# A decoder layer on 8 cores: decay products later, small loads apart, norms 3 to 7 on two engines, the output projection block by block

## The chip, the cores and the metric

One Trainium2 chip, all 8 NeuronCores, one launch. No core talks to another: core c takes half s = c % 2 of prompt sequence c // 2 (1,024 positions) and 16 of the 128 sample rows. The time is device microseconds of the slowest core, in three runs of the kernel before.

## The reference

One layer in float32. Each row of x is normed (root mean square), then projected to q, k, v, a gate, two numbers per head (decay and beta) and a pooling input.

```python
h = _rmsnorm(x, norm_pre_mix)
proj = h @ w_in
# conv of width 4 + SiLU on q, k, v; l2norm of q and k
beta = sigmoid(b_in); g = -exp(a_log) * softplus(a_in + dt_bias)
o_a, s_new = core(q, k, v, g, beta, s0)        # gated delta rule, 8 heads x 128, chunks
o_a = _rmsnorm(o_a) * silu(gate)
# pooling: windows 2, 4, 8, 16, mean minus token, a 256 x 256 map per group, scale
mix = concatenate([o_a, o_b]) @ w_out
x = x + _rmsnorm(mix, norm_post_mix)
hm = _rmsnorm(x, norm_pre_mlp)
ff = square(relu(hm @ w_up)) @ w_down
x = x + _rmsnorm(ff, norm_post_mlp)
```

Model width 2,048, MLP width 8,192. The outputs are both y, the delta-rule states and the last rows for conv and pooling.

## The kernel before

**Tiling.** Features lie on the partitions, positions along the free axis. A core first works through the preceding 1,024 positions (half 0; zeros when its own half is the first), of which only k, v and the decays matter, then through its own 1,040 rows (half 1). Positions come in three blocks of up to 347 columns (`BLK`). A weight unit is 1 MB of bfloat16 (256 output columns, or 512 of the down projection), cast from float32 by a load that GpSimd's queue issues (`load`, L1548) into one of four buffers `wbuf`; unit i waits until unit i - 4 has been read.

**First part.** `tables` lists projection blocks k = 0, 1, 2, ... (`FB`): 16 matmuls of 128 x 128 against up to 347 columns (L737), in four quarters q. Blocks 0 to 23 read units 0 to 3, position block by position block (0 to 7, 8 to 15, 16 to 23), and need 3, 6 and 8 scaled tiles of x. A conv block is then copied from PSUM with the first tap (ScalarE, L1386), gets three taps (VectorE, L999), a tanh (ScalarE, L1389) and the product of both (VectorE, L985), and goes to DRAM (SyncE's queue, L1720). `schedule` writes one order for all engines by hand and by a planner with fixed costs: projection quarters (`F`), the recurrences of head group 0 and 1 (`L`, from block 24 and 45 on; L771 to L835 on TensorE, L1168 on VectorE), and, at places fixed in `pre` and `norm_at`, the norms.

**Norms.** `N` g (half 0, g = 0 to 7, 128 positions) and `NM` g (half 1, 130) have three steps: square on ScalarE (L1327); column sums by 16 matmuls with ones (L655), Ln and Exp on ScalarE (L1339, L1341); the scale. In half 0 the scale is 16 VectorE operations (L958), in half 1 a GpSimd product with the root (L1653) and a VectorE product with the weight (L962). `AB` is the decay product: 16 matmuls of a scaled tile against `wab` (L668), right behind its scale; its first instance waits for both small loads of GpSimd's queue (`w_c` 32: `wab` and the pooling weights `wpl`, which stand behind the four weight units). `SC` and `SCS` turn its sums into decays and beta (L972 to L976, L1359 to L1362), `SG` sums decays along a chunk (L678 to L680). Each engine runs its own part of the order strictly in turn.

**Output projection.** 8 units of two features each: `OUT` has 48 groups (16 matmuls, L869) in the order unit, feature, position block, in five PSUM banks. ScalarE copies each group out and squares it (L1502, L1503); 48 matmuls with ones (L895) sum the squares. Then, per position block: mean square (VectorE, L1220), Ln and Exp (ScalarE, L1492, L1494), the scale in place (`mid_scale`, L1228, 16 operations), x added by GpSimd (L1666; x tiles by SyncE's queue, L1792), squares in pairs by ScalarE (L1515), 16 matmuls with ones (`mid_ss`, L912), mean square and root again, and the second scale into `hT` (`mid_h`, L1238). The sum x + norm is stored to DRAM (`y_mid`, L1796, L1798).

**MLP.** 24 `UP` groups of the first eight-feature slab go position block by position block and need `mid_h` of their block (`z_h`); relu on ScalarE (L1509), square on VectorE (L1256). All later up and down groups alternate by slabs (L869), 576 groups with the first.

## Time and profile before

| what | value |
|---|---|
| three runs, median (lowest to highest) | 2366.64 us (2364.41 to 2393.77) |
| profiled execution: its time, its span | 2365.15 us, 2363.5 us |
| spans of the 8 cores | 2349.8 to 2363.5 us |
| TensorE matmul busy | 1914.0 us, 81% |
| VectorE, ScalarE, GpSimd busy | 1115.8, 710.2, 595.5 us |

The span is that of core 0, the slowest. Matmul is PE in the rows, weight load PEld, VectorE DVE, ScalarE ACT, GpSimd POOL; SPq and POOLq are the DMA issues of a queue. Busy shares are averages over stages with different limits, so the stages are read one by one.

### The profile page before, as it was taken

How to read it: one execution, taken by the hardware profiler on the slowest of the kernel's cores; microseconds unless marked ns; L12 is line 12 of the kernel's file. 1: busy time of each engine (PE TensorE's matmuls, PEld its weight loads, DVE VectorE, ACT ScalarE, POOL GpSimd, SP SyncE). 2: the span in 40 equal slices, each digit the busy share in tenths (PEclk: the TensorE clock that was granted, in tenths of full speed). 3: DMA queues.
4: the chain of work that ended last, by engine and by line, in shares of the span. 5: the costliest groups of instructions: out<-in, count | busy, mean ns of one | idle time of the engine just before them, and what ended most of it. 6: DMA issues, size and time to landing. Idle time of an engine off the chain costs nothing.

```text
span 2363.5 us, 41575 instructions; the slowest of 8 cores (2349.8 to 2363.5 us)
## 1 busy us (share of the span) xinstructions
PE 1914.0 (81%) x14370; PEld 1282.7 (54%) x14370; DVE 1115.8 (47%) x2089; ACT 710.2 (30%) x1475; POOL 595.5 (25%) x660
## 2 busy tenths in 40 slices
PE   1665557788787778775979759999999999999994
PEld 1333335555555555443956436666666666666662
DVE  2555556677747775675110373333333323232357
ACT  1433455665445553443123322101001010101021
POOL 1003443644155535452100250202020202010011
PEclk9787779999999999997569879999999999999997
DMA  9224322113333233124213477454545454444636
GB/s 200 66 57 106 85 50 59 32 37 68 74 62 67 51 73 61 32 50 124 83 46 72 96 179 157 90 108 90 108 92 110 96 112 94 98 81 72 146 73 179
DMA packets 142264, 208.76 MB, mean 88 GB/s; under 512 B 47696, under 2 KB 122704, under 8 KB 127184
## 3 DMA queue, kind: packets, MB, share of 16 engines
q0 software_dynamic: 15584, 105.45, 25.2%
q1 hardware_dynamic: 126480, 100.65, 15.1%
q8 instruction: 125, 2.05, 0.4%
q14 instruction: 75, 0.61, 0.1%
HBM read 274.56 MB, written 38.27 MB: 132 GB/s over the span
## 4 chain that ended last, share of the span: by engine, by line
PE 62%; DVE 16%; issue 9%; ACT 6%; DMA 4%; POOL 2%; DVEq 1%; ACTq 0%; SPq 0%; POOLq 0%
PE pb L869 42%; PE pb L737 8%; PE pb L835 4%; DVE arena L999 4%; PE pb L723 2%; DMA wpl<-w_pool 2%; DVE arena L1168 2%; DVE arena L1228 1%; DVE arena L1292 1%; DVE arena L1017 1%; PE pb L771 1%; DVE hT L1238 1%; DVE hT L958 1%; DVE arena L985 1%; ACT arena L1389 1%
## 5 line engine op out<-in xcount | busy, mean ns | idle before, releaser
L869 PE MATMUL pb<-hT,wbuf 128*128 128x347 bf16 (+1 forms) x3840 | 577.3, 313 | 28.3 <-DVE hT L1238 26.9
L869 PEld LDWEIGHTS pb<-hT,wbuf 128*128 128x128 bf16 x3840 | 377.9, 98 | 224.5 <-issue 29.5
L869 PE MATMUL pb<-arena,wbuf 128*128 128x347 bf16 (+1 forms) x3072 | 468.3, 313 | 0.0
L869 PEld LDWEIGHTS pb<-arena,wbuf 128*128 128x128 bf16 x3072 | 300.3, 98 | 155.7
L737 PE MATMUL pb<-arena,wbuf 128*128 128x350 bf16 (+5 forms) x1920 | 336.4, 319 | 28.7 <-DVE arena L999 22.3
L1509 ACT ACTIVATE arena<-pb 128x347 bf16<-128x347 f32 (+1 forms) x192 | 88.2, 459 | 698.7 <-PE pb L869 698.7
L835 PE MATMUL pb<-arena 128*128 128x128 bf16 x2176 | 191.3, 231 | 107.9 <-DVE arena L1168 60.9
L1268 DVE TENSOR_TENSOR arena<-arena,pb 128x347 f32<-128x347 f32 (+1 forms) x336 | 172.3, 516 | 207.8 <-PE pb L869 207.8
L999 DVE SCALAR_TENSOR_TENSOR arena<-pb,pvh,arena 128x347 f32<-128x347 f32 (+3 forms) x360 | 205.2, 570 | 102.9 <-ACT arena L1386 83.1
L737 PEld LDWEIGHTS pb<-arena,wbuf 128*128 128x128 bf16 x1920 | 178.9, 99 | 121.7 <-issue 41.3
L835 PEld LDWEIGHTS pb<-arena 128*128 128x128 bf16 x2176 | 150.2, 104 | 169.3 <-issue 152.2
L1256 DVE TENSOR_TENSOR arena<-arena 128x347 bf16<-128x347 bf16 (+1 forms) x192 | 68.6, 363 | 356.1 <-ACT arena L1509 356.1
L1548 POOL DMA_DIRECT2D wbuf<-w_units x68 | 39.4, 580 | 669.3 <-PE pb L869 419.0
L1168 DVE TENSOR_TENSOR arena<-pb,arena 128x512 bf16<-128x512 f32 x192 | 131.7, 686 | 127.0 <-PE pb L835 121.6
L1463 ACT ACTIVATE arena<-pb 128x512 bf16<-128x512 f32 x192 | 114.7, 597 | 167.0 <-PE pb L835 165.7
L737 PE MATMUL pb<-hT,wbuf 128*128 128x344 bf16 (+1 forms) x768 | 154.7, 363 | 10.5 <-DVE arena L999 10.5
L985 DVE SCALAR_TENSOR_TENSOR arena<-arena 128x347 bf16<-128x347 f32 (+3 forms) x120 | 103.1, 859 | 121.9 <-ACT arena L1389 107.2
L1548 POOL DMA_DIRECT2D wbuf<-w_dunits x32 | 17.3, 540 | 402.6 <-PE pb L869 402.6
L737 PEld LDWEIGHTS pb<-hT,wbuf 128*128 128x128 bf16 x768 | 82.7, 112 | 61.8 <-issue 11.8
L1465 ACT ACTIVATE arena<-pb 128x512 bf16<-128x512 f32 x160 | 95.6, 598 | 37.8 <-PE pb L835 37.3
L1389 ACT ACTIVATE arena<-arena 128x347 f32<-128x347 f32 (+3 forms) x120 | 58.4, 487 | 115.5 <-DVE arena L999 115.1
L1386 ACT ACTIVATE arena<-pb,pvh 128x347 f32<-128x347 f32 (+3 forms) x120 | 64.6, 538 | 69.0 <-PE pb L737 69.0
(229 smaller groups left out, 1958.5 us busy)
## 6 DMA issues: line engine op xcount, KB each, us to landing
wbuf<-w_units POOLq DMA_DIRECT2D x68, 1024.0 KB, 8.4
wbuf<-w_dunits POOLq DMA_DIRECT2D x32, 1024.0 KB, 8.2
arena<-xm SPq DMA_DIRECT2D x8, 1040.0 KB, 5.6
arena<-xp SPq DMA_DIRECT2D x8, 1024.0 KB, 14.8
arena<-st_gdn SPq DMA_DIRECT2D x16, 512.0 KB, 4.2
o_gdn_s<-arena SPq DMA_DIRECT2D x16, 512.0 KB, 3.7
arena<-xr SPq DMA_DIRECT2D x16, 347.0 KB, 3.3
y_mid<-arena SPq DMA_DIRECT2D x2, 2776.0 KB, 16.4
```

Of the source, the lines that this page charges most:

```text
L737: ins = e.matmul(out=bk[:, 0:s["w"]], lhsT=wbuf[s["unit"] % 4][:, kc * 256 + s["j"] * 128:kc * 256 + (s["j"] + 1) * 128], rhs=src[:, kc, s ...
L835: ins = e.matmul(out=o4[h], lhsT=lt[:, h, :], rhs=rh[:, h, :], start=True, stop=True)
L869: ins = e.matmul(out=pb[b["pb"]][:, 0:n], lhsT=wbuf[s["unit"] % 4][:, kc * cols + s["j"] * 128:kc * cols + (s["j"] + 1) * 128], rhs=src[:, ...
L985: e.scalar_tensor_tensor(out=fo[cv % 2][:, 0:n], in0=th[v % 2][:, 0:n], scalar=1.0, in1=acc[v % 2][:, 0:n], op0=ALU.add, op1=ALU.mult).the ...
L999: e.scalar_tensor_tensor(out=acc[v % 2][:, 0:n], in0=bk[:, jj:jj + n], scalar=pvh[:, c:c + 1], in1=acc[v % 2][:, 0:n], op0=ALU.mult, op1=A ...
L1168: e.tensor_tensor(out=Tt[hh][1 - l % 2], in0=v4(t), in1=Tt[hh][l % 2], op=ALU.add).then_inc(gd[hh], 1)
L1256: e.tensor_tensor(out=uv, in0=uv, in1=uv, op=ALU.mult).then_inc(f_sq, 1)
L1268: e.tensor_tensor(out=dv, in0=dv, in1=pb[b["pb"]][:, 0:n], op=ALU.add).then_inc(f_dn, 1)
L1389: e.activation(out=th[v % 2][:, 0:n], in_=acc[v % 2][:, 0:n], func=AF.Tanh).then_inc(f_t, 1)
L1463: e.activation(out=Lm[hh][1 - int(nm[1]) % 2], in_=v4(t), func=AF.Copy).then_inc(ga[hh], 1)
L1465: e.activation(out=LTm[hh][1 - int(nm[1]) % 2], in_=v4(t), func=AF.Copy).then_inc(ga[hh], 1)
L1509: e.activation(out=blk(upT[s["G"] % 2], s["fc"], s["b"]), in_=pb[b["pb"]][:, 0:BLK[s["b"]][1]], func=AF.Relu).then_inc(f_re, 1)
```

## The change

- The decay products of half 0 (`AB` 0) leave their places behind each scale: six stand ahead of block 14, two ahead of block 17; `SC` goes from block 16 to 18, `SG` to 20. Those of half 1 go one norm later, the last two with their sums to blocks 41 and 42.
- The first decay product waits for `wab` alone. The pooling weights are loaded at block 26 (the first pooling block waits for them), and so is the conv state `brsT` in SyncE's queue.
- The scale of norms 3 to 7 of half 0 takes the form of half 1: GpSimd product, VectorE product.
- Output units 4 to 7 go position block by position block, so block 0 of all features is done two thirds of that half earlier. Its root, scale, add, squares and middle statistics are written between the groups of the blocks behind it, and the weight loads of the first up units are put between GpSimd's adds. VectorE's order becomes scale 0, second norm 0, scale 1, scale 2, second norm 1, second norm 2.

```diff
--- before.py
+++ after.py
@@ -236,12 +236,11 @@
-    for n8 in range(8):
-        w = unit("out", base["out"] + n8)
-        for j in H2:
-            for b in range(3):
-                x = group(w, st="out", i=len(out))
-                out.append(dict(bank=x["idx"], unit=w, f=n8 * 2 + j, j=j, b=b, new=(j == 0 and b == 0)))
+    wo = [unit("out", base["out"] + n8) for n8 in range(8)]
+    for n8, j, b in ([(n8, j, b) for n8 in range(4) for j in H2 for b in range(3)] +
+                     [(n8, j, b) for b in range(3) for n8 in range(4, 8) for j in H2]):
+        x = group(wo[n8], st="out", i=len(out))
+        out.append(dict(bank=x["idx"], unit=wo[n8], f=n8 * 2 + j, j=j, b=b, new=(j == 0 and b == 0)))
@@ -317,23 +316,27 @@
         norm_at[24 + 2 * g, 3] = [("NM", g, 1)]
-        norm_at[25 + 2 * g, 3] = [("NM", g, 2), ("AB", 1, g)]
-    norm_at[25 + 14, 3] += [("AB", 1, 8), ("SC", 1), ("SCS", 0), ("SG", 1)]
-    pre = {0: [("N", 0, 0), ("N", 1, 0), ("N", 0, 1), ("N", 2, 0), ("N", 1, 1), ("N", 0, 2), ("N", 2, 1), ("N", 1, 2), ("AB", 0, 0), ("N", 2, 2),
-               ("AB", 0, 1), ("AB", 0, 2)]}
+        norm_at[25 + 2 * g, 3] = [("NM", g, 2)]
+        if g:
+            norm_at[25 + 2 * g, 2] = [("AB", 1, g - 1)]
+    norm_at[41, 0] = [("AB", 1, 7), ("AB", 1, 8), ("SC", 1), ("SCS", 0)]
+    norm_at[42, 0] = [("SG", 1)]
+    pre = {0: [("N", 0, 0), ("N", 1, 0), ("N", 0, 1), ("N", 2, 0), ("N", 1, 1), ("N", 0, 2), ("N", 2, 1), ("N", 1, 2), ("N", 2, 2)]}
...
     pre[3] = [("N", 3, 1)]
-    pre[4] = [("N", 3, 2), ("N", 4, 0), ("AB", 0, 3)]
+    pre[4] = [("N", 3, 2), ("N", 4, 0)]
     pre[5] = [("N", 4, 1)]
-    pre[6] = [("N", 4, 2), ("N", 5, 0), ("AB", 0, 4)]
+    pre[6] = [("N", 4, 2), ("N", 5, 0)]
     pre[7] = [("N", 5, 1)]
-    pre[8] = [("N", 5, 2), ("AB", 0, 5)]
+    pre[8] = [("N", 5, 2)]
...
     pre[11] = [("N", 6, 1)]
-    pre[12] = [("N", 6, 2), ("N", 7, 0), ("AB", 0, 6)]
+    pre[12] = [("N", 6, 2), ("N", 7, 0)]
     pre[13] = [("N", 7, 1)]
-    pre[14] = [("N", 7, 2), ("AB", 0, 7), ("NH",)]
-    pre[16] = [("SC", 0), ("SG", 0)]
+    pre[14] = [("N", 7, 2), ("NH",)] + [("AB", 0, c) for c in range(6)]
+    pre[17] = [("AB", 0, 6), ("AB", 0, 7)]
+    pre[18] = [("SC", 0)]
+    pre[20] = [("SG", 0)]
@@ -595,9 +598,12 @@
         NPOOL = 17
+        MS, MH, UPL = (0, 2, 3), (1, 4, 5), (8, 8, 8, 10)
+        OI = {(s["f"], s["b"]): i for i, s in enumerate(OUT)}
...
         SEMS = dict(p=gp, a=ga, d=gd, g=gg, f_d=f_d, f_m=f_m, f_a=f_a, s_dv=s_dv, s_ac=s_ac)
+        KP = min(s["k"] for s in FB if s["kind"] == "pool")
@@ -660,9 +666,8 @@
                     e.wait_ge(n_ms, 8)
-                    e.wait_ge(w_c, 32)
                 if half == 0 and c == 0:
-                    e.wait_ge(w_c, 32)
+                    e.wait_ge(w_c, 16)
@@ -691,6 +696,8 @@
                     last = max(x["d1"] for x in FB if x["kind"] == "u" and x["ch"] // 2 == g)
+                    if k == KP:
+                        e.wait_ge(w_c, 32)
@@ -888,24 +895,9 @@
-            def out_ss(f):
-                for b in range(3):
-                    c0, n = BLK[b]
-                    e.wait_ge(o_ev, 2 * (f * 3 + b + 1))
-                    ins = e.matmul(out=pb[5 + b][:, 0:n], lhsT=onesb[:], rhs=osq[:, f, c0:c0 + n], start=(f == 0), stop=(f == 15))
-                    if f == 15:
-                        ins.then_inc(o_ss, 1)
-
-            for s in OUT:
-                ff(s, mixT, 16, 256)
-                if s["b"] == 2 and s["f"] >= 2:
-                    out_ss(s["f"] - 2)
-            out_ss(14)
-            out_ss(15)
-
...
                 c0, n = BLK[b]
-                e.wait_ge(z_ms, b + 1)
+                e.wait_ge(z_ms, MS[b] + 1)
@@ -913,14 +905,41 @@
-            mid_ss(0)
+            def out_ss(b, f):
+                c0, n = BLK[b]
+                e.wait_ge(o_ev, 2 * (OI[f, b] + 1))
+                ins = e.matmul(out=pb[5 + b][:, 0:n], lhsT=onesb[:], rhs=osq[:, f, c0:c0 + n], start=(f == 0), stop=(f == 15))
+                if f == 15:
+                    ins.then_inc(o_ss, 1)
+
+            for s in OUT:
+                b, f = s["b"], s["f"]
+                ff(s, mixT, 16, 256)
+                if f < 8:
+                    if b == 2 and f >= 2:
+                        for x in range(3):
+                            out_ss(x, f - 2)
+                    continue
+                if b and f < 10:
+                    out_ss(b - 1, f + 6)
+                if f == 8:
+                    out_ss(b, 6)
+                elif f == 9:
+                    out_ss(b, 7)
+                else:
+                    out_ss(b, f - 2)
+                if (b, f) == (2, 9):
+                    mid_ss(0)
+            out_ss(2, 14)
+            out_ss(2, 15)
+
...
                 ff(s, hT, 16, 256)
-                if i == 1:
+                if i == 4:
                     mid_ss(1)
-                if i == 8:
+                if i == 10:
@@ -952,13 +971,17 @@
                 i = 8 * half + g
-                if half == 0:
+                if i < 3:
...
                                                      in1=nrs[i % 3][:, 0:128], op0=ALU.mult, op1=ALU.mult)
+                elif half == 0:
+                    e.wait_ge(n_gx, i - 2)
+                    ins = e.tensor_tensor(out=hTp[:, :, 3 + 128 * g:131 + 128 * g], in0=xpb[g % 3],
+                                          in1=pvec[:, PV_PREMIX:PV_PREMIX + 16].unsqueeze(2).to_broadcast([128, 16, 128]), op=ALU.mult)
                 else:
-                    e.wait_ge(n_gx, g + 1)
+                    e.wait_ge(n_gx, i - 2)
@@ -1221,7 +1244,9 @@
                 n = BLK[b][1]
-                e.wait_ge(z_rs, 2 * (b + 1))
+                e.wait_ge(o_ss, b + 1)
+                ms(b)
+                e.wait_ge(z_rs, 2 * MS[b] + 2)
@@ -1233,18 +1258,15 @@
                 ms(b)
-                e.wait_ge(z_rs, 6 + 2 * (b + 1))
+                e.wait_ge(z_rs, 2 * MH[b] + 2)
...
-            for b in range(3):
-                e.wait_ge(o_ss, b + 1)
-                ms(b)
             mid_scale(0)
+            mid_h(0)
             mid_scale(1)
-            mid_h(0)
@@ -1332,10 +1354,10 @@
                 e.wait_ge(n_ss, i + 1)
-                if i >= 3:
-                    e.wait_ge(n_h, min(i, 11) - 2)
-                if i >= 11:
-                    e.wait_ge(n_gx, i - 10)
+                if 3 <= i < 6:
+                    e.wait_ge(n_h, i - 2)
+                if i >= 6:
+                    e.wait_ge(n_gx, i - 5)
@@ -1495,28 +1517,44 @@
                 e.wait_ge(gg[hh], Y(15, "ob"))
+            def x1_sq(b, p):
+                c0, n = BLK[b]
+                e.wait_ge(z_ad, b * 8 + p + 1)
+                e.activation(out=hT[:, 2 * p:2 * p + 2, c0:c0 + n], in_=ffa[:, 2 * p:2 * p + 2, c0:c0 + n], func=AF.Square).then_inc(z_sq, 1)
+
             for s in OUT:
-                n = BLK[s["b"]][1]
+                b, f, n = s["b"], s["f"], BLK[s["b"]][1]
...
                 e.wait_ge(mm, s["bank"] + 1)
-                e.activation(out=blk(ffa, s["f"], s["b"]), in_=src, func=AF.Copy).then_inc(o_ev, 1)
-                e.activation(out=blk(osq, s["f"], s["b"]), in_=src, func=AF.Square).then_inc(o_ev, 1)
-            for b in range(3):
-                rsqrt(b, b)
+                e.activation(out=blk(ffa, f, b), in_=src, func=AF.Copy).then_inc(o_ev, 1)
+                e.activation(out=blk(osq, f, b), in_=src, func=AF.Square).then_inc(o_ev, 1)
+                if b == 1 and f == 10:
+                    rsqrt(0, MS[0])
+                if b == 1 and f > 10:
+                    for p in ((0,), (1, 2), (3,), (4, 5), (6, 7))[f - 11]:
+                        x1_sq(0, p)
+                if (b, f) == (2, 10):
+                    rsqrt(0, MH[0])
+                if (b, f) == (2, 14):
+                    rsqrt(1, MS[1])
...
-            for b in range(3):
-                c0, n = BLK[b]
-                for p in range(8):
-                    e.wait_ge(z_ad, b * 8 + p + 1)
-                    e.activation(out=hT[:, 2 * p:2 * p + 2, c0:c0 + n], in_=ffa[:, 2 * p:2 * p + 2, c0:c0 + n], func=AF.Square).then_inc(z_sq, 1)
-                    if b == 2:
-                        relu(UP[p])
-                rsqrt(b, 3 + b)
-            for s in UP[8:]:
+            for p in range(4):
+                x1_sq(1, p)
+            rsqrt(2, MS[2])
+            for p in range(4, 8):
+                relu(UP[p - 4])
+                x1_sq(1, p)
+            rsqrt(1, MH[1])
+            for p in range(8):
+                if p < 6:
+                    relu(UP[4 + p])
+                x1_sq(2, p)
+            rsqrt(2, MH[2])
+            for s in UP[10:]:
@@ -1638,28 +1676,36 @@
                 load(i)
-            e.dma_start(out=wpl[:], in_=w_pool.ap().rearrange("g (c p) d -> p g c d", p=128)).then_inc(w_c, 16)
...
                     k, q = it[1], it[2]
+                    if (k, q) == (26, 0):
+                        e.dma_start(out=wpl[:], in_=w_pool.ap().rearrange("g (c p) d -> p g c d", p=128)).then_inc(w_c, 16)
...
                     g = it[1]
+                    if it[0] == "N" and g >= 3:
+                        e.wait_ge(n_rs, g + 1)
+                        e.tensor_tensor(out=xpb[g % 3], in0=xpb[g % 3], in1=nrs[g % 3][:, 0:128].unsqueeze(1).to_broadcast([128, 16, 128]),
+                                        op=ALU.mult).then_inc(n_gx, 1)
...
             nfirst = UP[0]["unit"] + 4
-            for i in range(NIN + 4, nfirst):
+            for i in range(NIN + 4, NIN + 8):
...
                     q = b * 8 + p
+                    for j, at_q in enumerate(UPL):
+                        if at_q == q:
+                            load(NIN + 8 + j)
@@ -1740,8 +1786,9 @@
                 xload(g, 0)
-            e.dma_start(out=brsT[:], in_=stT_d.ap()).then_inc(s_dma, 16)
             for it in ORDER:
+                if it == ("F", 26, 0):
+                    e.dma_start(out=brsT[:], in_=stT_d.ap()).then_inc(s_dma, 16)
```

## Rows read from the trace of the kernel before

**Rows 1.** The page's section 2: granted clock of TensorE in 40 slices.
```profile
PEclk9787779999999999997569879999999999999997
```

**Rows 2.** Stages, core 0: stretch, length, busy us of each engine, clock, DMA share, GB/s.
```profile
0.00:56.00 56.00, 5.60 (x48) 4.88 (x48) 15.45 (x57) 9.03 (x11) 7.02 (x30) 1.00 0.96 211
...
240.00:1214.00 974.00, 728.34 (x6315) 508.62 (x6312) 598.29 (x1062) 453.21 (x978) 403.60 (x468) 0.88 0.28 62
...
1450.00:2290.00 840.00, 840.00 (x5762) 555.59 (x5760) 268.79 (x568) 90.29 (x195) 94.08 (x105) 1.00 0.50 98
```

**Rows 3.** Timeline of the start: start us, us, engine, line, operation [idle before <-releaser].
```profile
24.48 8.49 DVE L958 SCALAR_TENSOR_TENSOR hT<-arena,pvec_sb 128x128 bf16<-128x128 f32 x32 [4.11 <-ACT arena L1341]
...
56.51 1.43 PE L668 MATMUL pb<-wab,hT 128*128 128x16 bf16 x48 [30.52 <-DMA wpl<-w_pool]
...
63.31 1.93 DVE L999 SCALAR_TENSOR_TENSOR arena<-pb,pvh,arena 128x342 f32<-128x342 f32 x3 [30.34 <-ACT arena L1386]
```

**Rows 4.** Landings of the four weight loads issued by 7 us, and of the x tiles.
```profile
DMA to landing us min/median/max: 19.2/31.5/45.1
...
DMA to landing us min/median/max: 5.3/14.8/20.9
```

**Rows 5.** Timeline of blocks 2 to 16 (tap of block 2, norm 3, block 4, tap 16).
```profile
74.58 1.93 DVE L999 SCALAR_TENSOR_TENSOR arena<-pb,pvh,arena 128x342 f32<-128x342 f32 x3 [1.99 <-ACT arena L1386]
...
76.43 4.28 DVE L958 SCALAR_TENSOR_TENSOR hT<-arena,pvec_sb 128x128 bf16<-128x128 f32 x16
...
81.29 4.77 PE L737 MATMUL pb<-hT,wbuf 128*128 128x345 bf16 x16
...
87.32 1.28 ACT L1339 ACT_TABLE_LOAD   x1 [3.76 <-PE pb L655]
...
89.92 1.93 DVE L999 SCALAR_TENSOR_TENSOR arena<-pb,pvh,arena 128x342 f32<-128x342 f32 x3 [5.67 <-ACT arena L1386]
...
164.40 1.93 DVE L999 SCALAR_TENSOR_TENSOR arena<-pb,pvh,arena 128x341 f32<-128x341 f32 x3
```

**Rows 6.** Waits from 196 to 356 us: total us, times, longest.
```profile
PE pb L668 <- DVE arena L962: 39.2, 8, 9.3
...
DVE arena L999 <- ACT arena L1386: 14.3, 7, 2.5
```

**Rows 7.** Timeline of norm 2 of the main half: GpSimd and VectorE.
```profile
240.09 4.21 POOL L1653 TENSOR_TENSOR arena<-arena 128x2080 f32<-128x2080 f32 x1 [8.81 <-ACT arena L1341]
...
241.93 2.75 DVE L985 SCALAR_TENSOR_TENSOR arena<-arena 128x342 bf16<-128x342 f32 x1 [7.04 <-ACT arena L1389]
...
244.26 1.32 POOL L1565 TENSOR_TENSOR arena<-utri,gG 128x512 f32<-128x512 f32 x1
...
244.60 0.56 DVE L999 SCALAR_TENSOR_TENSOR arena<-pb,pvh,arena 128x341 f32<-128x341 f32 x1
...
247.49 2.32 DVE L962 TENSOR_TENSOR arena<-arena,pvec_sb 128x2080 bf16<-128x2080 f32 x1
```

**Rows 8.** Timeline of TensorE from the output projection to the first up groups.
```profile
1214.39 23.96 PE L869 MATMUL pb<-hT,wbuf 128*128 128x347 bf16 x144 [1.43 <-DVE hT L1162]
...
1384.42 7.76 PE L869 MATMUL pb<-hT,wbuf 128*128 128x347 bf16 x32 [24.54 <-DVE hT L1238]
...
1411.04 4.06 PE L869 MATMUL pb<-hT,wbuf 128*128 128x347 bf16 x16 [2.33 <-DVE hT L1238]
...
1417.29 62.99 PE L869 MATMUL pb<-hT,wbuf 128*128 128x347 bf16 x426
```

**Rows 9.** Timeline of the other engines between the two projections.
```profile
1339.14 35.17 DVE L1228 SCALAR_TENSOR_TENSOR arena<-arena,pvec_sb,brsT 128x347 f32<-128x347 f32 x32 [0.42 <-ACT brsT L1494]
...
1342.30 0.79 ACT L1515 ACTIVATE hT<-arena 128x694 bf16<-128x694 f32 x1 [1.33 <-POOL arena L1666]
...
1376.01 8.02 DVE L1238 SCALAR_TENSOR_TENSOR hT<-arena,pvec_sb,brsT 128x347 bf16<-128x347 f32 x16 [1.27 <-ACT brsT L1494]
...
1396.45 14.33 DVE L1238 SCALAR_TENSOR_TENSOR hT<-arena,pvec_sb,brsT 128x347 bf16<-128x347 f32 x16 [1.27 <-ACT brsT L1494]
```

## The prediction

> **What bounds it now.** I read the table of stages first, then the timelines at the seams. The last 912 us are a packed TensorE: from 1450 to 2290 us it is busy 840.00 of 840 us at a granted clock of 1.00 [rows 1, 2]. Nothing in the change touches that. The time lies ahead of it. From 240 to 1214 us TensorE is busy 728 of 974 us [rows 2]; the order there is fixed on every engine, so whatever makes its start earlier moves all of it. Three places are left, and each is a queue held up by something not yet needed: the start, the norms of both halves, and the seam between output projection and MLP. The profiled execution took 2365.15 us (span 2363.5, and 1.65 around it); the median is 1.5 us above it.
>
> **A. The start: -24.7 us.** TensorE stands until 56.51 for the load of the pooling weights, which the first decay product waits for as if it were its own; the first three scales were done at 24.48 + 8.49 = 33.0 [rows 3]. The change puts the decay products behind block 13, and the pooling weights and the conv state behind block 26, where 0.5 and 0.6 MB land beside an idle memory queue: nothing. The first projection block needs three scaled tiles (33.0) and weight unit 0: issued at 5.3, landed after 19.2, so 24.5 [rows 4]. It starts at 33.1 instead of 57.8, and VectorE's first conv tap comes at 38.6 instead of 63.31. Does a load then become the bound? Unit 3 lands last (6.8 + 45.1 = 51.9) and is first read by block 6; even at the fastest pace seen, 3.1 us a block (VectorE 1.93, the rest copy and tanh), block 6 comes after three norms' work at about 60. Tile 3 of x is squared at 42 and was issued at 20.45 with a landing of at most 20.9, so 41.4, and it loses the conv state ahead of it. No bound.
>
> **B. Norms 3 to 7: -14.7 us.** Now each pair of blocks with a norm is a ring: tap of block 2 at 74.58, scale 76.43 to 80.7, decay product, block 4 from 81.29, statistics, two table switches, tap of block 4 at 89.92: 15.3 us [rows 5]. Without the decay product TensorE has block 4 and the statistics ready, and ScalarE sets the pace. A pair costs 2 x 3.1 us, plus 1.9 for the square and 0.7 for Ln and Exp and 2 x 1.28 for the tables [rows 5], together 11.4; with hand-over 11.6. So 3.7 less. This holds for norms 3 and 6, and 3.0 for norm 4 (its pair took 14.6). For norm 5 it doesn't: block 8 reads tile 5, and the new scale is no earlier. It was Exp, copy 0.55, taps 1.93, scale 4.28, so 6.7 after Exp; it becomes GpSimd 4.1 and VectorE 2.3, 6.5 after Exp [rows 5, 7]. There only the decay product's 0.6 goes at best (0.4). Norm 7's pair loses 2.1: six decay products (2.7 us of TensorE) stand there, but TensorE is ahead. Sum 12.9, and the decay values themselves, split over blocks 18 and 20 without a wait for their matmul, 1.8. Together the 101 us from tap 0 (63.31) to tap 16 (164.40) [rows 3, 5] become 86.
>
> What speaks against it is the new GpSimd product. VectorE's product of two SBUF operands stretches to 2.75 us and ends exactly when GpSimd's 4.21 us do; the tap, which reads PSUM and SBUF, takes its usual 0.56 inside a GpSimd operation [rows 7]. The first kind runs during the table load, ahead of GpSimd, so I cost it nothing; bounds: 0, and 5 x 2 us if the taps block as well. The Trainium skill (SBUF — State Buffer, "The single rule") has the pair of ports of VectorE and GpSimd as an exclusive lock, which VectorE wants with two SBUF inputs. By that rule the taps go free, as in the row; were every VectorE operation locked out, B would be 10 us smaller.
>
> **C. Norms of the main half: -18.3 us.** Here the decay product stands directly behind its scale. TensorE waited 39.2 us for it in 8 waits [rows 6], with a quarter of a block behind each. It goes one norm later and finds its scale done. The gain can't be 39: behind scale and product, VectorE waited 14.3 us for the copies in 7 waits, and past that VectorE is itself the ring (19.5 us a norm become about 17.3). I take 14.3, the nearer row, and for the last one, with the sums behind it, 4 (its wait of 2.4, part of 3.0 before the sums). Bounds 0 (the lane's recurrences become the ring) and 39.2. GpSimd's own load issues have nothing behind them that waits.
>
> **D. Output to MLP: -23.9 us.** Now: first output matmul 1214.39, last of the 816 (48 groups of 16 and 48 statistics, 0.148 us each, 2.4 more at the low clock) 1337.6. Then TensorE idles, but for 16 statistics, until 1384.42; it stalls 2.3 at 1408.7, and 15 groups after 1417.29 the first 24 up groups end at 1452.8 [rows 8]. That is 238.4 us.
>
> After: let 0 be the first group of unit 4, 61.9 us after the first output matmul. One group with its statistic is 2.51.
> - Block 0 ends at 20.1, its statistics at 25.2. ScalarE takes the root after the eviction of the third group of block 1: 29.7. VectorE scales 29.7 to 47.3, since beside GpSimd's adds 32 operations took 35.17 [rows 9]. The last square is 19.9 after the start (now 1339.14 to 1359.0): 49.6.
> - TensorE reaches the middle statistics at 45.2 and, behind them, six groups. It is held until 50.4, 2.5 us beyond the work, plus 2 for the low clock of the two, 1.2 GHz (4.06 instead of 2.37 for a group after a wait of 2.3 [rows 8]). Output ends near 68.
> - VectorE: the pre-MLP norm of block 0, GpSimd still held by weight loads, 8.0 [rows 9], to 64.7. The scale of block 1: 66.3 to 83.9.
> - ScalarE's second root sits before the first relu and waits for VectorE's statistics behind block 1: 85.5. So TensorE does up groups 0 to 4 (to 80), stands, gets the middle statistics 1 at 90 and groups 5 to 7 at 98. This stall is new, and free only as long as group 8 waits longer.
> - VectorE: scale of block 2, 8 us as now (GpSimd waits for x tiles behind the 2.8 MB store), root, norm of block 1 with the adds beside it 14.3 [rows 9]: 109.5. Group 8 starts.
> - 16 groups and 16 statistics 40.3, restart 2, a last wait under 1: 152.6.
>
> 61.9 + 152.6 = 214.5 against 238.4. Of the moved loads, units 0 to 2 of up are issued at 49, 55 and 60 and land 8.4 later, needed from 68; unit 3 (issued about 71) is needed at 83. Bounds: 3.4 less if the adds stay beside block 2's scale instead; 6 more if the restarts cost nothing and the middle stall vanishes.
>
> Sum 24.7 + 14.7 + 18.3 + 23.9 = 81.6: 2365.15 - 81.6 = 2283.5, and 1.5 for the median: **2285**.
>
> **Rivals.**
> 1. *The lanes are the ring in C* (0 instead of 18.3). For it: four to seven recurrence steps between the norms, with waits of up to 5.4 us on VectorE. Against: those waits end when GpSimd's product does, a part of the norm. 2303. Chance 0.14.
> 2. *C pays its whole wait* (39.2): 2262. Against: VectorE's two to three free us a norm. 0.10.
> 3. *The start is paced by memory*: tiles 3 to 5 or unit 3 come ten us after their use, as the memory queues were busy 0.96 of the first 56 us [rows 2]. 2295; with the taps blocked as well 2305. 0.13.
> 4. *The seam gives back half*: the squares between the output evictions hold ScalarE's queue, banks come free late, group 8 waits for block 2's adds as well. D 12: 2297. 0.08.
> 5. *Slower*: the low clock in the MLP stage. Place: its 576 groups, of which one at the low level costs 4.06 - 2.37 = 1.7 us [rows 8]; it decides from 81.6 / 1.7 = 48 groups. At 80 it is 2420. For it: the low level appears after every pause. Against: the stage has no pause and 1.00 throughout [rows 2], and the change alters nothing in it. 0.02.
> 6. *The moved loads don't free the start* (another semaphore holds the first block): A 0, 2310. The wait named is the pooling weights' alone and the third scale is 23.5 us older. 0.03.
>
> **Numbers.** The forecast has 0.50. Two rivals at once (1 with 3 or 4) give 2313 to 2320. The range 2260 to 2316 takes in rivals 1 to 4 and 6 and the bounds of B and D; beyond it are 1 with 3 in full and 5. This kernel can tell 2%, 47 us, from no change: every case but a meeting of several, and 5, lies beyond it. Faster 0.90, within 0.07, slower 0.03.
>
> **What would show it.** A: first projection matmul near 33, no wait on the pooling weights. B: about 11.6 us between the taps of blocks 2, 4, 6; GpSimd products of 4.1; tap 16 near 125. C: no wait of the decay product; norms every 17 us. D: first up group 68 us after unit 4 starts, two pauses of TensorE inside the first block of up, the first 24 up groups ending 214 us after the first output matmul. The forecast is wrong if taps stretch to GpSimd's end, if a square waits for x tile 3, or if TensorE waits at a recurrence where it waited at a decay product.

## The result: 2278.31 us against 2366.13 us

The changed kernel takes **2278.31 us** (median of 4 runs, 2271.59 to 2488.82); the kernel before took 2366.13 us beside it (4 runs, 2364.41 to 2393.77). The ratio is **0.9593**, with a 95% interval of 0.9503 to 0.9683: 4.1% faster. Forecast were 2285 us and a range of 2260 to 2316. The run of 2488.82 us, in which the cores of one die had granted clocks of 0.81 to 0.83, is left out of the ratio, as such runs are below, while that of 2393.77 us is in it and makes the interval wide (against the other three alone the ratio would be 0.962). The profiled execution took 2275.58 us, with spans of 2254.3 to 2273.7 us on the eight cores (before: 2349.8 to 2363.5).

Page of the changed kernel: busy time of each engine, TensorE's granted clock in 40 slices, the costliest lines (busy us, mean ns | idle before them, releaser), and landings.

```profile
PE 1910.7 (84%) x14370; PEld 1284.4 (56%) x14370; DVE 1101.0 (48%) x2014; ACT 709.9 (31%) x1475; POOL 611.2 (27%) x665
...
PEclk9888898999999999995589899999999999999997
...
L876 PE MATMUL pb<-hT,wbuf 128*128 128x347 bf16 (+1 forms) x3840 | 579.1, 313 | 4.2 <-DVE hT L1263 1.8
...
L1022 DVE SCALAR_TENSOR_TENSOR arena<-pb,pvh,arena 128x347 f32<-128x347 f32 (+3 forms) x360 | 204.9, 569 | 50.9 <-ACT arena L1408 31.9
```

What is to be seen: before the matmuls on `hT` (L876) TensorE is idle for 4.2 us in all, 1.8 of them until the norm in front of up is done (28.3 and 26.9 in the kernel before). Before VectorE's taps (L1022) it is 50.9 us (102.9 before). The seam between output projection and MLP is in the 23rd and 24th of the clock's slices, at 8 and 7 tenths in [rows 1], at 8 and 9 here.

**Where the 88.6 us went.** The table cuts the profiled executions at these events, mean of all eight cores, in us: the starts of VectorE's first conv tap, of its first main-half scale, of the fifth update of the recurrent state, of the first output matmul and of ScalarE's 24th relu (the first 24 up groups), and then the end. The span of a core is the sum. All kernels of this study are in it.

| kernel | A: start | B: to the first main-half scale | C: to state update 5 | recurrences | D: seam | MLP | sum |
|---|---|---|---|---|---|---|---|
| before | 62.3 | 144.2 | 222.3 | 780.2 | 237.2 | 910.0 | 2356.1 |
| after | 38.2 | 127.7 | 194.4 | 783.2 | 212.8 | 911.2 | 2267.5 |
| difference | -24.1 | -16.5 | -27.9 | +3.0 | -24.4 | +1.2 | -88.6 |
| loads_only | 38.6 | 146.3 | 222.5 | 784.4 | 237.3 | 910.2 | 2339.3 |
| loads_back | 38.4 | 129.6 | 193.7 | 785.0 | 214.4 | 914.8 | 2275.8 |
| no_seam | 38.5 | 128.9 | 193.1 | 785.1 | 236.8 | 910.1 | 2292.5 |
| scale_vector | 38.6 | 127.6 | 194.5 | 783.2 | 213.8 | 913.6 | 2271.4 |
| main_early | 38.8 | 129.6 | 222.8 | 785.6 | 213.6 | 911.4 | 2301.8 |
| decay_twice | 38.5 | 128.1 | 193.9 | 785.5 | 214.1 | 913.4 | 2273.5 |
| scale_twice | 38.6 | 128.7 | 209.2 | 785.2 | 213.6 | 911.4 | 2286.7 |
| stores_last | 38.2 | 129.4 | 194.9 | 787.2 | 215.3 | 914.6 | 2279.5 |
| product_twice | 37.5 | 130.2 | 214.5 | 783.6 | 212.5 | 912.5 | 2290.7 |
| main_on_vector | 37.4 | 126.8 | 191.1 | 786.4 | 213.3 | 910.6 | 2265.7 |

Read down a column for what a run of an untouched stretch scatters: 37.4 to 38.8 in A, 126.8 to 130.2 in B and 910 to 915 in the MLP. So a difference of under 3 us in one stretch is not told apart by one profile of each.

**The start.** Timeline of the changed kernel: the first projection block and the first tap.

```profile
31.84 9.68 PE L744 MATMUL pb<-hT,wbuf 128*128 128x345 bf16 x48 [7.13 <-DVE hT L977]
...
37.36 1.93 DVE L1022 SCALAR_TENSOR_TENSOR arena<-pb,pvh,arena 128x342 f32<-128x342 f32 x3 [5.66 <-ACT arena L1408]
```

These answer to [rows 3]: where TensorE waited 30.52 us for the pooling weights, it waits 7.13 us for the third scale and starts at once.

**Norms 3 to 7.** The same timeline at norms 3 and 4: GpSimd's new product, a tap inside it, VectorE's scale.

```profile
48.24 4.50 POOL L1692 TENSOR_TENSOR arena<-arena 128x2048 f32<-128x2048 f32 x1 [40.82 <-ACT arena L1363]
...
48.63 1.93 DVE L1022 SCALAR_TENSOR_TENSOR arena<-pb,pvh,arena 128x342 f32<-128x342 f32 x3 [2.00 <-ACT arena L1408]
50.64 1.28 ACT L1411 ACT_TABLE_LOAD   x1 [2.11 <-DVE arena L1022]
...
52.84 2.30 DVE L981 TENSOR_TENSOR hT<-arena,pvec_sb 128x2048 bf16<-128x2048 f32 x1 [2.29 <-POOL arena L1692]
...
60.61 1.93 DVE L1022 SCALAR_TENSOR_TENSOR arena<-pb,pvh,arena 128x342 f32<-128x342 f32 x3 [1.93 <-ACT arena L1408]
```

The taps of blocks 2 and 4 are 11.98 us apart (15.3 in [rows 5]), and a tap takes its 1.93 us with GpSimd's product all around it.

**The main half.** Waits of the changed kernel from 160 to 300 us (total us, times, longest).

```profile
POOL arena L1696 <- ACT arena L1363: 38.6, 6, 12.3
DVE arena L1008 <- ACT arena L1411: 34.5, 8, 5.9
...
PE pb L842 <- DVE arena L1191: 20.2, 8, 5.0
...
PE pb L792 <- DVE arena L1160: 8.2, 2, 5.0
```

TensorE's wait for the scale before a decay product (39.2 us in [rows 6]) isn't in the list any more; its longest is now at a step of the recurrences (L842), which had 16.9 us in the kernel before. A second one there (L792, 8.2 us) had none before. What is left is what norm and lanes wait for in one another: GpSimd's product for the root, VectorE for the tanh. The eight scales start at 165.17, 181.28, 196.72, 216.01, 231.17, 252.88, 268.66 and 283.23 us: 16.9 us apart, where the kernel before had 20.7 (207.80 to 352.82).

**The seam.** TensorE and VectorE of the changed kernel; the zero of the prediction, the first group of unit 4, is at 1210.84.

```profile
1240.75 17.26 DVE L1253 SCALAR_TENSOR_TENSOR arena<-arena,pvec_sb,brsT 128x347 f32<-128x347 f32 x16 [3.87 <-ACT brsT L1516]
...
1275.39 13.08 DVE L1253 SCALAR_TENSOR_TENSOR arena<-arena,pvec_sb,brsT 128x347 f32<-128x347 f32 x16 [1.61 <-ACT brsT L1516]
...
1260.64 0.46 PE L904 MATMUL pb<-hT,onesb 128*128 128x347 bf16 x2 [1.06 <-ACT hT L1523]
1260.93 2.51 PE L876 MATMUL pb<-hT,wbuf 128*128 128x346 bf16 x16
...
1277.30 11.96 PE L876 MATMUL pb<-hT,wbuf 128*128 128x347 bf16 x80
1289.10 1.35 PE L904 MATMUL pb<-hT,onesb 128*128 128x347 bf16 x8
1295.11 0.74 PE L904 MATMUL pb<-hT,onesb 128*128 128x347 bf16 x2 [4.67 <-ACT hT L1523]
...
1301.44 9.83 PE L876 MATMUL pb<-hT,wbuf 128*128 128x347 bf16 x48
1313.11 7.28 PE L876 MATMUL pb<-hT,wbuf 128*128 128x347 bf16 x48 [1.84 <-DVE hT L1263]
...
1326.51 0.45 PE L904 MATMUL pb<-hT,onesb 128*128 128x346 bf16 x2 [2.17 <-ACT hT L1523]
1328.80 0.73 PE L904 MATMUL pb<-hT,onesb 128*128 128x346 bf16 x2 [1.83 <-ACT hT L1523]
1329.33 33.09 PE L876 MATMUL pb<-hT,wbuf 128*128 128x347 bf16 x208
```

The 24.54 us pause of [rows 8] is gone. In its place TensorE waits at the sums of the squares of each block (L904): 1.06 us for block 0, 8.24 us in four waits up to 1301.44 for block 1, and 5.87 us in four waits up to 1329.33 for block 2.

### The profile page after: what moved, and what is told of

The parts are those of the page before. It is cut to its first block, busy times and chain, and to the rows that moved or that the text cites. A ratio compares the mean times of both kernels' runs of the same rounds, so it can differ in the third digit from the quotient of the medians.

```text
span 2273.7 us, 41505 instructions; the slowest of 8 cores (2254.3 to 2273.7 us)
## 1 busy us (share of the span) xinstructions
PE 1910.7 (84%) x14370; PEld 1284.4 (56%) x14370; DVE 1101.0 (48%) x2014; ACT 709.9 (31%) x1475; POOL 611.2 (27%) x665
## 4 chain that ended last, share of the span: by engine, by line
PE 61%; DVE 14%; issue 9%; ACT 6%; DMA 6%; POOL 2%; DVEq 1%; ACTq 0%; SPq 0%; POOLq 0%
PE pb L876 41%; PE pb L744 8%; PE pb L842 4%; DVE arena L1022 4%; PE pb L730 2%; DVE arena L1191 2%; DMA arena<-xr 2%; DVE arena L1314 2%; DVE arena L1040 1%; DVE arena L1008 1%; PE pb L778 1%; ACT arena L1411 1%; DMA sc_kT<-arena 1%; DMA sc_vT<-arena 1%; DVE arena L1253 1%
## 5 line engine op out<-in xcount | busy, mean ns | idle before, releaser
L876 PE MATMUL pb<-hT,wbuf 128*128 128x347 bf16 (+1 forms) x3840 | 579.1, 313 | 4.2 <-DVE hT L1263 1.8
L876 PEld LDWEIGHTS pb<-hT,wbuf 128*128 128x128 bf16 x3840 | 377.7, 98 | 200.2 <-issue 5.3
L876 PE MATMUL pb<-arena,wbuf 128*128 128x347 bf16 (+1 forms) x3072 | 466.2, 312 | 0.0
L876 PEld LDWEIGHTS pb<-arena,wbuf 128*128 128x128 bf16 x3072 | 299.6, 98 | 154.4
L842 PE MATMUL pb<-arena 128*128 128x128 bf16 x2176 | 193.2, 232 | 113.3 <-DVE arena L1191 68.3
L842 PEld LDWEIGHTS pb<-arena 128*128 128x128 bf16 x2176 | 151.5, 104 | 175.5 <-issue 159.3
L1022 DVE SCALAR_TENSOR_TENSOR arena<-pb,pvh,arena 128x347 f32<-128x347 f32 (+3 forms) x360 | 204.9, 569 | 50.9 <-ACT arena L1408 31.9
L744 PE MATMUL pb<-hT,wbuf 128*128 128x344 bf16 (+1 forms) x768 | 147.8, 348 | 26.7 <-DVE arena L1022 13.1
L1586 POOL DMA_DIRECT2D wbuf<-w_dunits x32 | 17.3, 540 | 403.6 <-PE pb L876 403.6
L1487 ACT ACTIVATE arena<-pb 128x512 bf16<-128x512 f32 x160 | 95.3, 596 | 37.9 <-PE pb L842 37.4
L1408 ACT ACTIVATE arena<-pb,pvh 128x347 f32<-128x347 f32 (+3 forms) x120 | 64.6, 538 | 16.1 <-PE pb L744 16.1
```

Of the source, the lines that this page charges most:

```text
L744: ins = e.matmul(out=bk[:, 0:s["w"]], lhsT=wbuf[s["unit"] % 4][:, kc * 256 + s["j"] * 128:kc * 256 + (s["j"] + 1) * 128], rhs=src[:, kc, s ...
L842: ins = e.matmul(out=o4[h], lhsT=lt[:, h, :], rhs=rh[:, h, :], start=True, stop=True)
L876: ins = e.matmul(out=pb[b["pb"]][:, 0:n], lhsT=wbuf[s["unit"] % 4][:, kc * cols + s["j"] * 128:kc * cols + (s["j"] + 1) * 128], rhs=src[:, ...
L1022: e.scalar_tensor_tensor(out=acc[v % 2][:, 0:n], in0=bk[:, jj:jj + n], scalar=pvh[:, c:c + 1], in1=acc[v % 2][:, 0:n], op0=ALU.mult, op1=A ...
L1487: e.activation(out=LTm[hh][1 - int(nm[1]) % 2], in_=v4(t), func=AF.Copy).then_inc(ga[hh], 1)
```

## The experiments

All edits are to the changed kernel, but for the first, which is to the one before. Times are the whole kernel's, one run each where nothing else is said; "stretch" is a column of the table above. The edits are shortened; "..." stands for what is left out.

**The small loads alone (loads_only).** On the kernel before, `w_pool` and the conv state are loaded at block 26 and not at the start; the decay products keep their place.

```diff
-            e.dma_start(out=wpl[:], in_=w_pool...).then_inc(w_c, 16)      # behind the first weight units
+                    if (k, q) == (26, 0):
+                        e.dma_start(out=wpl[:], in_=w_pool...).then_inc(w_c, 16)
-                    e.wait_ge(w_c, 32)                                    # decay product
+                    e.wait_ge(w_c, 16)
...
```

> The kernel before with only the two small loads moved (pooling weights and conv state to block 26, the first decay product waits for its own weights alone). Every decay product stays behind its scale. My theory (the start is held by one semaphore, not by the decay product's place): the first tanh comes 23 to 25 us earlier than before (65.6 us in the mean of the cores), everything behind keeps its length, total 2366 - 24 = 2342. Rival (the decay products must leave the start as well, since three of them stand in front of the first block): less than 22 us.

Measured: 2349.1 us, beside 2371.32 for the kernel before on the same chip. Stretch A is 38.6 as in the changed kernel; B (146.3 against 144.2), C and D stay within what a stretch scatters. Timeline of this kernel:

```profile
25.38 0.62 PE L668 MATMUL pb<-wab,hT 128*128 128x16 bf16 x16
28.52 0.57 PE L668 MATMUL pb<-wab,hT 128*128 128x16 bf16 x16 [2.53 <-DVE hT L960]
32.72 0.57 PE L668 MATMUL pb<-wab,hT 128*128 128x16 bf16 x16 [3.63 <-DVE hT L960]
33.15 8.55 PE L739 MATMUL pb<-hT,wbuf 128*128 128x345 bf16 x48
```

The decay products run between the scales and cost nothing; what cost was the load that the first of them waited for.

**The small loads back (loads_back).** The counterpart: in the changed kernel both loads return to the start, and the decay products stay late (behind block 13) and wait for both again.

```diff
+            e.dma_start(out=wpl[:], in_=w_pool...).then_inc(w_c, 16)      # behind the first weight units
-                    if (k, q) == (26, 0):
-                        e.dma_start(out=wpl[:], in_=w_pool...).then_inc(w_c, 16)
-                    e.wait_ge(w_c, 16)                                    # decay product
+                    e.wait_ge(w_c, 32)
...
```

> The changed kernel with the two small loads back at the start; the decay products stay late. My theory: the first projection block waits for neither load, so the first tanh is at most 1.5 us later than in the changed kernel (41.5), by the 0.6 MB of conv state ahead of x tile 3; the total stays within 2 us of the changed kernel's (2278). Rival (memory paces the start, so small loads apart are worth their bytes, 1.1 MB at 0.2 MB per us): 4 to 6 us later.

Measured: 2289.18 us in the profiled run, A 38.4. The first block starts at 34.90 on its slowest core (31.84 above), and the mean over the cores shows no difference. So either edit alone frees the start, and the two together do not add. The 8 us more than the changed kernel's mean lie in B (1.9), the recurrences (1.8), D (1.6) and the MLP (3.6), stretches that scatter by as much.

**The seam undone (no_seam).** Output units, output statistics, both norms and weight loads between the projections as before; the rest of the change stays.

```diff
-    for n8, j, b in ([(n8, j, b) for n8 in range(4) ...] + [(n8, j, b) for b in range(3) for n8 in range(4, 8) for j in H2]):
+    for n8 in range(8):
+        for j in H2:
+            for b in range(3):
...
```

> The changed kernel with the old output projection and seam (output units 4 to 7 not by position block, both norms behind the projection). My theory: everything up to the first output matmul as in the changed kernel, from there to the end of the first 24 up groups 237 us instead of 213.6, total 23 us above the changed kernel: 2301. Rival (the seam's gain also comes from the earlier part, such as another state of the memory queues): another length of either stretch by over 3 us.

Measured: 2301.54 us; D is 236.8, 24.0 more than in the changed kernel, and everything ahead of it is as early as there. The seam's gain is its own.

**GpSimd's product out of norms 3 to 7 (scale_vector).** VectorE scales these tiles in 16 operations again.

```diff
-                if i < 3:
+                if half == 0:
                     ... 16 x e.scalar_tensor_tensor(out=hTp[...], in0=xpb[g % 3][:, kc, :], scalar=pc(PV_PREMIX + kc), in1=nrs[i % 3][:, 0:128], ...)
-                    if it[0] == "N" and g >= 3:
-                        e.tensor_tensor(out=xpb[g % 3], in0=xpb[g % 3], in1=nrs[g % 3]...).then_inc(n_gx, 1)   # GpSimd
...
```

> The changed kernel with norms 3 to 7 of half 0 scaled by 16 VectorE operations as before (no GpSimd product there). My theory: the scale ends 6.7 us after Exp instead of 6.5 to 6.9, so the stretch from the first tanh to the first scale of the main half (124.4 us in the changed kernel) stays within 2 us. Rival (the GpSimd product relieves VectorE by 2 us a norm on its path): 8 to 10 us longer. Second rival (GpSimd's product costs, since VectorE waits for it): 3 to 5 us shorter.

Measured: 2278.92 us; B 127.6 against 127.7. Tap to tap of each second block, mean over the cores:

| taps of blocks | 0-2 | 2-4 | 4-6 | 6-8 | 8-10 | 10-12 | 12-14 | 14-16 | 16-18 |
|---|---|---|---|---|---|---|---|---|---|
| before | 11.3 | 15.1 | 14.4 | 11.8 | 10.0 | 15.1 | 11.5 | 11.8 | 6.6 |
| after | 11.3 | 12.0 | 11.3 | 11.6 | 10.0 | 12.0 | 9.6 | 6.2 | 10.8 |
| scale_vector | 11.3 | 11.6 | 11.6 | 11.4 | 10.0 | 11.6 | 10.0 | 6.2 | 10.3 |

Sharing the scale between two engines is worth nothing. The loads are not behind B's gain either (loads_only has 146.3), so what is left for it are the decay products, which no longer stand behind the scales, and the decay values (`SC`, `SG`), which moved too; no run moves these alone.

**Decay products of the main half early again (main_early).** In the main half alone, each decay product stands right behind its own scale and the last two with their sums at block 39, as before.

```diff
-        norm_at[25 + 2 * g, 3] = [("NM", g, 2)]
-        if g:
-            norm_at[25 + 2 * g, 2] = [("AB", 1, g - 1)]
-    norm_at[41, 0] = [("AB", 1, 7), ("AB", 1, 8), ("SC", 1), ("SCS", 0)]
-    norm_at[42, 0] = [("SG", 1)]
+        norm_at[25 + 2 * g, 3] = [("NM", g, 2), ("AB", 1, g)]
+    norm_at[25 + 14, 3] += [("AB", 1, 8), ("SC", 1), ("SCS", 0), ("SG", 1)]
```

> The changed kernel with the decay products of the main half directly behind their scales again (and their sums at block 39). My theory: all of the 28 us between the first scale of the main half and the fifth state update is the wait of TensorE there: that stretch is 222 us again instead of 194, the other stretches stay, total 2278 + 28 = 2306. Rival (part of the 28 comes from the faster first part, which leaves the queues in another state): 204 to 214 us.

Measured: 2309.69 us in the profiled run. C is 222.8, as before the change to 0.5 us. Its waits from 165 to 325 us:

```profile
DVE arena L1005 <- ACT arena L1408: 46.7, 8, 7.0
...
PE pb L670 <- DVE arena L982: 39.3, 8, 9.3
```

The wait of [rows 6] is back with its 39.3 us in 8, and C is 28.4 us longer (222.8 less 194.4). All of C's gain is the place of these products and of the sums behind the last. It lies between the first and the eighth scale, where main_early has 144.3 us, the kernel before 144.6 and the changed kernel 116.4 (mean of the cores); the sums behind it show nothing.

**The decay products doubled (decay_twice).** Each decay product of the main half is issued twice.

```diff
-                for kc in range(16):
+                for kc in (list(range(16)) * (1 + half)):
```

> The changed kernel with each decay product of the main half computed twice (16 more matmuls, 0.43 to 0.55 us, nine times; same result). My theory: TensorE is ahead of VectorE there now, so the stretch of 194.4 us grows by at most 1 us. Rival (TensorE is the ring of the main half's norms, which would explain why the gain was 28 and not 14 us): by 4 to 5 us.

Measured: 2281.0 us, C 193.9. One decay product more takes TensorE 0.40 us (32 matmuls in 0.95 us, 16 in 0.55); nine of them leave no mark. Here their work costs nothing that one profile shows; what cost in main_early is where TensorE's queue stood while they waited for the scale.

**The VectorE scale doubled (scale_twice).** In the main half the scale of each tile is written twice, one behind the other.

```diff
+                    e.tensor_tensor(out=hTm[...], in0=xmb[g % 2], in1=pvec[...], op=ALU.mult).then_inc(n_dd, 1)
+                    e.wait_ge(n_dd, g + 1)
                     ins = e.tensor_tensor(out=hTm[...], in0=xmb[g % 2], in1=pvec[...], op=ALU.mult)
...
```

> The changed kernel with VectorE's scale of each main-half norm computed twice (2.3 us more on VectorE, eight times; same result). My theory: VectorE is the ring now, so the stretch of 194.4 us grows by 16 to 19 us. Rival (the ring runs over ScalarE's table switches and the recurrences, and VectorE has slack behind its scale): by less than 8 us. If a GpSimd operation is delayed too, up to 22 us.

Measured: 2296.17 us; C is 209.2, 14.8 more. Between the first and the eighth scale it is 130.0 us against 116.4: 13.6 of the 7 x 2.3 = 16.1 us added. A longer scale now shows in the time with nearly its whole length.

**GpSimd's product doubled (product_twice).** The other half of the same norm.

```diff
+                        e.tensor_tensor(out=xmb[g % 2], in0=xmb[g % 2], in1=nrs[(8 + g) % 3]..., op=ALU.mult).then_inc(n_dd, 1)
+                        e.wait_ge(n_dd, g + 1)
                         e.tensor_tensor(out=xmb[g % 2], in0=xmb[g % 2], in1=nrs[(8 + g) % 3]..., op=ALU.mult).then_inc(n_gx, 1)
...
```

> The change, with GpSimd's product of each main-half norm done twice (4.20 us more of GpSimd per norm; the output changes, since the norm's factor is multiplied in twice). The doubled VectorE scale cost its whole 2.3 us a norm. Theory: the ring of the main half runs through the norm itself (square, sums, root with two table loads, GpSimd product, VectorE scale, next block), so this costs its whole length too: the seven intervals between the first and the eighth main-half scale go from 116.4 to about 145.8 us (7 x 4.2), the end comes some 29 us later, 2305. Rival: VectorE's own queue is the ring (it is busy 11.4 of 16.7 us and waits only for ScalarE's tanh), with GpSimd's product beside it: then part of the 4.2 is absorbed, intervals 125 or less, end below 2290.

Measured: 2296.92 us; 135.1 us between the first and the eighth scale, 18.7 more, which lies between the two theories: about two thirds of the 7 x 4.2 = 29.4 us. Timeline of one norm of this kernel:

```profile
214.65 4.21 POOL L1696 TENSOR_TENSOR arena<-arena 128x2080 f32<-128x2080 f32 x1 [3.67 <-ACT arena L1363]
216.47 2.76 DVE L1008 SCALAR_TENSOR_TENSOR arena<-arena 128x341 bf16<-128x341 f32 x1 [4.63 <-ACT arena L1411]
219.01 4.31 POOL L1699 TENSOR_TENSOR arena<-arena 128x2080 f32<-128x2080 f32 x1
223.41 3.08 DVE L985 TENSOR_TENSOR arena<-arena,pvec_sb 128x2080 bf16<-128x2080 f32 x1 [1.35 <-POOL arena L1699]
```

VectorE waits 1.35 us here (2.35 at the next norm), not the 4.3 that were added: it has taps to do meanwhile. Its 2.76 us product of two SBUF operands ends with the first GpSimd product (219.23 and 218.86), as in [rows 7].

**The main half's norms by VectorE alone (main_on_vector).** An attempt to beat both kernels: no GpSimd product in the main half, 16 operations of VectorE instead.

```diff
-                    e.wait_ge(n_gx, i - 2)
-                    ins = e.tensor_tensor(out=hTm[...], in0=xmb[g % 2], in1=pvec[...], op=ALU.mult)
+                    e.wait_ge(n_rs, i + 1)
+                    for kc in range(16):
+                        ins = e.scalar_tensor_tensor(out=hTm[:, kc, ...], in0=xmb[g % 2][:, kc, :], scalar=pc(PV_PREMIX + kc),
+                                                     in1=nrs[i % 3][:, 0:WM], op0=ALU.mult, op1=ALU.mult)
```

> The change, with the main-half norms scaled by VectorE alone in one operation per tile (16 scalar_tensor_tensor of 128x130), without GpSimd's product: an attempt to beat both kernels. A row of the change has 32 such operations of 128 columns in 8.49 us at the start, so 4.3 us a norm instead of 4.20 on GpSimd and then 2.33 on VectorE with 0.2 of hand-over. Theory (the ring runs through the norm): 2.4 us less a norm, the seven intervals go from 116.4 to about 100, and the end comes 17 us earlier, 2262. Rival (VectorE's own queue is the ring): VectorE has 2.0 us more a norm and nothing less, so the intervals go to about 130 and the end to 2292. In between, if the freed 2.4 runs into VectorE's queue (11.4 + 2.0 = 13.4 us busy of what would be 14.3): 110 and 2272.

Measured: 2272.45 us (median of 4, 2270.57 to 2472.47), ratio to the kernel before on its chip 0.9594 (0.9572 to 0.9616), against 0.9593 (0.9503 to 0.9683) of the change: no difference that these runs can show. From first to eighth scale it is 111.7 us, 4.7 less, where the first theory had 16 less and its rival 14 more. What came is the case that was put between them (110 us, end at 2272). VectorE's lines from 160 to 300 us, of this kernel and then of the changed one:

```profile
L986 DVE SCALAR_TENSOR_TENSOR arena<-arena,pvec_sb 128x130 bf16<-128x130 f32 x128 | 40.7, 396 | 0.0
...
L1009 DVE SCALAR_TENSOR_TENSOR arena<-arena 128x341 bf16<-128x341 f32 (+1 forms) x17 | 8.8, 519 | 31.3 <-ACT arena L1414 31.3
```

```profile
L1008 DVE SCALAR_TENSOR_TENSOR arena<-arena 128x341 bf16<-128x341 f32 (+1 forms) x17 | 29.8, 1754 | 34.9 <-ACT arena L1411 34.5 <-issue 0.4
...
L985 DVE TENSOR_TENSOR arena<-arena,pvec_sb 128x2080 bf16<-128x2080 f32 x8 | 18.7, 2336 | 0.0
```

The scale costs VectorE 22.0 us more (40.7 less 18.7), and its products with the tanh 21.0 less (29.8 less 8.8), since there is no GpSimd product of the norm that they wait out. VectorE's work is so the same in both.

**The stores last (stores_last).** At the seam, SyncE's queue stored `y_mid` of block 0 and 1 ahead of the next block's x tiles, and the adds waited for those. Here both stores go behind all the x tiles.

```diff
-                if b:
-                    cp, np_ = BLK[b - 1]
-                    e.dma_start(out=y_mid.ap()[:, :, cp:cp + np_], in_=ffa[:, :, cp:cp + np_]).then_inc(z_y, 16)
+            for b in H2:                                                  # behind the loop over all x tiles
+                cp, np_ = BLK[b]
+                e.dma_start(out=y_mid.ap()[:, :, cp:cp + np_], in_=ffa[:, :, cp:cp + np_]).then_inc(z_y, 16)
```

> The changed kernel with the stores of the sums of position blocks 0 and 1 (2.8 MB each) issued behind all x tiles instead of ahead of those of block 2. My theory: block 2's adds wait for x tiles only because the store is ahead of them (first add 10.9 us idle); without it TensorE's waits of 6 us at the third middle statistics shrink, while block 2's scale gets slower beside the adds (13 to 17.6 us): the seam from first output matmul to the end of the first 24 up groups takes 207 to 210 us instead of 213.6, total 2273. Rival (the scale beside the adds delays up group 8 by as much as the statistics win): 213 to 216 us, no change. Second rival (the stores now collide with the weight loads behind): over 216 us.

Measured: 2284.98 us (median of 4), ratio to the kernel before 0.9617 (0.9598 to 0.9635), no better than the change; D 215.3 against 212.8. Timeline of this kernel, VectorE, TensorE and one add of block 2 by GpSimd:

```profile
1293.69 20.69 DVE L1253 SCALAR_TENSOR_TENSOR arena<-arena,pvec_sb,brsT 128x346 f32<-128x346 f32 x16 [2.91 <-ACT brsT L1516]
...
1303.05 3.40 POOL L1712 TENSOR_TENSOR arena<-arena 128x692 f32<-128x692 f32 x2 [0.61 <-DMA arena<-xr]
...
1316.09 9.42 DVE L1263 SCALAR_TENSOR_TENSOR hT<-arena,pvec_sb,brsT 128x347 bf16<-128x347 f32 x16 [1.28 <-ACT brsT L1516]
...
1325.76 9.55 PE L876 MATMUL pb<-hT,wbuf 128*128 128x347 bf16 x48 [13.26 <-DVE hT L1263]
1335.15 2.51 PE L904 MATMUL pb<-hT,onesb 128*128 128x346 bf16 x16
```

And the same place in the changed kernel:

```profile
1290.17 13.03 DVE L1253 SCALAR_TENSOR_TENSOR arena<-arena,pvec_sb,brsT 128x346 f32<-128x346 f32 x16 [1.27 <-ACT brsT L1516]
...
1304.90 7.95 DVE L1263 SCALAR_TENSOR_TENSOR hT<-arena,pvec_sb,brsT 128x347 bf16<-128x347 f32 x16 [1.28 <-ACT brsT L1516]
...
1310.76 6.45 POOL L1712 TENSOR_TENSOR arena<-arena 128x692 f32<-128x692 f32 x3 [10.88 <-DMA arena<-xr]
```

The adds, no longer starved for 10.88 us, run beside the scale of block 2, which stretches from 13.03 to 20.69 us. Up group 8 waits 13.26 us instead of 1.84; the stall at the sums of block 2 (now 16 matmuls in 2.51 us without a wait) is gone. One was exchanged for the other. How an add stretches a scale is seen in the single operations: each of the adds beside it makes one of VectorE's 16 operations take 1.84 or 1.85 us instead of 0.57. Four such make 13.03 us of the 7.9 without, and ten make 20.69.

## Why the prediction was right, and where it was off

**The mechanism.** Forecast was a sum of four gains, 81.6 us; measured are 88.6, each in its own stretch. C and D are shown by undoing them alone (main_early, no_seam), A by giving it to the kernel before (loads_only), B by what is left when the loads and GpSimd's product are ruled out. Faster by over 2%, given 0.90, is what came. The total is nearer than C, since recurrences and MLP, forecast 0, took back 4.2 us.

**A, forecast -24.7, measured -24.1.** The first block was to start at 33.1 and starts at 31.84; the first tap was to come at 38.6 and comes at 37.36. No further load became a bound. What the forecast told as one step is two, of which either is enough (loads_only and loads_back).

**B, forecast -14.7, measured -16.5.** The pairs of blocks 2 to 4, 4 to 6, 6 to 8, 10 to 12 and 12 to 14 gain 3.1, 3.1, 0.1, 3.1 and 1.9 us, 11.3 in all, where 3.7, 3.0, 0.4, 3.7 and 2.1 were said. The decay values taken apart gain 5.6 at the pair 14 to 16, where 1.8 was said, but 4.2 of that come back at the pair 16 to 18, where their first part stands now (6.6 to 10.8 us). From tap 18 to the first main-half scale it is 3.8 us shorter, which was not forecast and is not explained by any run. So the sum came near with its terms off both ways.

That GpSimd's product neither helps nor harms held, though it took 4.50 or 3.81 us and not 4.1: taps stayed at 1.93 us inside it. By a lock on all of VectorE's operations B would have lost 10 us. The Trainium skill (SBUF — State Buffer, "Who interferes with whom") says that a VectorE instruction with at most one input in SBUF, outside its two-port modes, does not contend with GpSimd; the traces agree with 1.93 us inside a product of 4.50.

**C, forecast -18.3, measured -27.9: the step that missed.** The step was to take VectorE's wait of 14.3 us as what the gain is, with 4 for the last norm, because past that VectorE was to be the ring at 17.3 us a norm, from 19.5. Both ends of that were off. The kernel before took 20.7 us a norm on the mean of the seven intervals of the first and the eighth scale (145.02 us), the 19.5 being of its quicker ones; and the changed one takes 16.6 (116.4 / 7, all cores). VectorE was no ring in either kernel. Its work in these seven intervals is 78.9 us before and 79.1 after, 11.3 a norm, on the slowest core of each. The rows below have stretch, length and then busy us (and instructions) of PE, PEld, DVE, ACT and POOL, of the kernel before and of the changed one:

```profile
207.80:352.80 145.00, 80.44 (x709) 55.41 (x709) 78.88 (x97) 70.15 (x103) 61.49 (x42) 0.75 0.27 73
```

```profile
165.17:283.23 118.06, 76.91 (x694) 55.23 (x695) 79.09 (x98) 69.49 (x103) 62.43 (x43) 0.81 0.41 99
```

What shrank is its idle time, by 27.1 us: the 14.3 us of waits for the copies are gone, as forecast, and so are 10.0 us of its waits for the tanh (41.7 to 31.7), which the forecast left as they were. The 4 us for the sums behind the last norm were not there: from the eighth scale to state update 5 it is 77.7 us before and 78.0 after. The nearer row was TensorE's own 39.2 us, with 28.4 us lost when the products are back in their places (main_early). The rest shows at the recurrences, where TensorE's waits for VectorE grew from 16.9 to 20.2 us (L842) and by a new one of 8.2 (L792). That is the forecast's own sign of being wrong, for 11.5 of the 39.2 us. The rival that C pays its whole wait (2262) was about as far off on its side, 39.2 against 27.9.

What sets the pace now: a longer VectorE scale shows with 13.6 of 16.1 us and a longer GpSimd product with 18.7 of 29.4, more decay products with nothing. With the product gone and the scale longer (main_on_vector) it is 0.7 us a norm shorter. Which waits close the ring was not shown; no run lengthened ScalarE's part.

**Recurrences, forecast 0, measured +3.0.** The kernel before has 780.2 us there; all eleven others have 783.2 to 787.2, among them loads_only, whose code differs from it in the start alone (784.4). So it isn't the norms or the seam, and 3 us is what a stretch scatters here. Whether 780.2 is one low draw or an earlier start costs something there stays open; each kernel has one profile.

**D, forecast -23.9, measured -24.4, with errors that cancel.** Counted from 1210.84: the scale of block 0 to 47.2 (47.3 said), TensorE held until 49.8 (50.4), first up group at 66.5 (68), sums of block 1 done and groups 5 to 7 beginning at 90.6 (90). Then:
- Group 8 starts at 102.3, and not at 109.5. The scale of block 1 took 13.1 us where 17.6 were said, because only four of GpSimd's adds ran beside it, the others late for want of x tiles (the fifth at 1292.35, 11.7 us after the load of its tile was issued at 1280.68). But those other four then ran beside the scale of block 2, which took 13.0 where 8 were said, so the two cancel. What made group 8 early is the norm of block 1, 7.95 us and not 14.3, since no long chain of adds ran beside it, and VectorE's start, 1.8 us ahead of the forecast by then.
- The sums of block 2 were to wait under 1 us. They take from 1320.23 to 1329.33, 9.1 us for what is 2.5 without a wait: squares behind adds behind x tiles that stood in SyncE's queue behind a store of 2.8 MB.

TensorE's 24th up group then ends at 151.6, as against 152.6. The sum is right to 1.0 us, and neither of the two steps behind it was, so its closeness is luck. stores_last shows that they are two sides of one thing: when the adds aren't starved, they stretch the scale and the norm. The 2 us for the low clock at the first restart were not there: the group right behind the 1.06 us wait took 2.51 us, like those ahead of it. A low clock came at the second one instead (granted clock 0.50 from 1295.11 to 1301.44 us), where 48 matmuls took 9.83 us that take 7.28 at 1313.11.

**Rivals.** The lanes as ring of C: no, 27.9 came, though 11.5 us of TensorE's wait moved to them. The start paced by memory: the only loads waited for up to 125 us are those of the constants at the very start and of the first three x tiles (9.7 us in three waits of ScalarE, 10.9 before). The seam giving half back: no, 24.4. The low clock in the MLP: 1.00 from 1400 to 2200 us on the slowest core, TensorE busy 800.00 of 800.

## What to carry to other kernels

Look for the instruction that stands at the head of an in-order queue and waits for something that only it needs; what it costs is what is behind it, not its own duration. At the start of this kernel either moving it or freeing it of the wait was enough, not both. To price such a move take the wait of the engine that is held up, as an upper end, and compare whole periods of the loop over all its repetitions; the wait of an engine further down is only a part. Before that engine is called the next limit, add up its busy time in the stretch (here 79 of 145 us). Where two engines' operations hold each other up, freeing the one that a transfer starves can gain nothing: ask first which operation it would then run beside.

## What the runs showed of the hardware

- A VectorE product of two SBUF operands that begins inside a GpSimd product ends when that does: 2.76 us instead of 0.5 (product_twice). Taking the GpSimd product away gave 21.0 us of VectorE back (main_on_vector). The 16 operations of one scale at the seam took 13.03 us beside four adds of GpSimd and 20.69 us beside ten (stores_last).
- It went the other way too. In the kernel before, an add of GpSimd that began at 1385.21 inside the scale of block 2 took 8.04 us instead of 1.5, while VectorE's 16 operations kept their 0.56 us each. What decides between the two is open.

```profile
1383.95 7.91 DVE L1228 SCALAR_TENSOR_TENSOR arena<-arena,pvec_sb,brsT 128x346 f32<-128x346 f32 x16
...
1385.21 11.01 POOL L1666 TENSOR_TENSOR arena<-arena 128x692 f32<-128x692 f32 x3 [8.91 <-DVE arena L1228]
```

The second row holds three adds, of 8.04, 1.52 and 1.52 us.

- GpSimd's 128x2048 float32 product took 4.50, 3.81, 4.51, 4.51 and 3.81 us at norms 3 to 7, the 128x2080 one of the main half 4.20 to 4.23. The two of 3.81 are those in the second of three buffers; why is open.
- Short pauses of TensorE were followed by either level of its clock (1.2 and 2.4 GHz). After 1.06 us a pair of sums took 0.46 us and the next group 2.51 (granted clock 1.00), after 4.67 us a pair took 0.74 us (0.50); in [rows 8] a pause of 2.33 us was followed by a group of 4.06 (0.60). At the sums of block 2 a pause of 2.17 us was followed by a pair of 0.45 us and the next one, 1.83 us, by a pair of 0.73, so the length of the last pause alone does not tell which.
